# A hybrid attention and recurrence layer on one core: the 64-token tile projected with its high and low parts side by side, scores and softmax taken map by map, some decay distances moved to VectorE

## Chip, core and metric

One NeuronCore of a Trainium2 chip runs the whole program in one launch. The metric is device time in microseconds (us), the median of several executions; lower is better. The engines are named as the profile names them: PE (TensorE matmuls; PEld its weight loads), DVE (VectorE), ACT (ScalarE), POOL (GpSimd) and SP (which only issues DMAs).

## What is computed

One layer over 2048 prompt frames of a new stream and 64 next frames of a running one, 1024 features, float32:

```python
qa, ka, va, za, qr, fr, ir, zr = _project(_rmsnorm(hp, norm_g[l]), w_in[l])
oa = _diff_attn_blocked(q, k, v, lam, slopes)      # p1 - lam * p2, two softmax maps a head
h_p, orec = _rec_scan(rq, rk, rlf, rv)             # gated linear recurrence, 128x128 state a head
hp = hp + _merge(oa, orec, za, zr, subln_g[l], rec_norm_g[l], lam_init, w_out[l])
...
y_prompt = _rmsnorm(hp, final_g)
```

The same is done for the 64 sample frames, whose attention also sees 128 cached keys and whose recurrence starts from a given state. There are four attention heads, each with two maps (query and key halves of 64) and values of 128, and four recurrence heads of 128x128. In the recurrence the decay between two frames is the exponential of a difference of running sums of log gates (`cum`); it is formed for blocks of 128 frames in levels of halves (64, 32, 16, 8, 4 frames).

## The kernel before

The program is written by hand, engine by engine, with semaphores (`need` waits for one). There is no scheduler: each engine runs its instructions in the order in which its function writes them. The work goes head by head (h = 0 to 3), and in a head tile by tile (t = 0 to 16): tiles 0 to 15 are 128 prompt frames each, tile 16, called SAMPLE, holds the 64 sample frames in a tile of 128 columns. A float32 product is made of three single passes: high part of x by high part of w, high by low, low by high.

For a tile, PE runs `project` (lines 541 to 580): two halves of 512 columns, b = 1 first (recurrence columns), then b = 0 (attention columns), each of 8 steps kt of three 128x512 matmuls, which is 48 passes a tile; SAMPLE gets the same 48. Between the steps of tile t stands work of tile t - 1: the attention scores (`qk`, line 691, two matmuls a unit, one unit for each chunk of up to 512 keys and each map), the recurrence's scores (`rec_scores`, lines 594 to 602, before step kt = 2 of b = 0) and `transpose_recurrence` of tile t (lines 662 to 664, before kt = 6 of b = 0). Then `attend` (lines 632 to 641) turns the probabilities of t - 1 and multiplies them with the values.

ACT, for tile t: `recurrence_columns` (lines 861 to 868) reads half b = 1; `softmax_exp` of t - 1 (line 921) makes both maps' exponentials; `copy_recurrence` (893 to 895); `attention_columns` (845 to 853) reads half b = 0, with the copies of the turned probabilities (`copy_weights`, 882) woven in; `copy_qk`, `sum_squares`, `decay_exp` (930, the exponentials of the decay distances) and the gates. In tile SAMPLE it also rounds the next head's weights to their high parts (`split_weights`, 812).

DVE, for tile t: `recurrence_columns` (1138, 1139), `sum_scores` of t - 1 (1100, 1107), `combine` of t - 1 (1196 to 1199: first map minus lambda times second), `accumulate_decay` (1159: the running sum), `split_qk` (1127, 1117), and `biased_scores` of t (1176: takes scores from PSUM, adds the bias, keeps the maximum), which waits for the `qk` of PE in tile t + 1 and has `finish` (1147 to 1154) and `apply_decay` (1205, 1206: decayed keys) inside it. It runs in the order chunk by chunk, both maps of a chunk together, then one instruction for both negative maxima (1186). For a tile of one chunk, `apply_decay` comes at its end:

```python
                if len(chunks) == 1:
                    if before:
                        finish(*before)
                    if t < SAMPLE:
                        apply_decay(h, t)
```

POOL, for tile t: `exponents` (1408 to 1414, thirteen instructions for the decay distances, after DVE's running sum), `head_scales`, `apply_decay` (1382, 1387: decayed queries) and `gates` (1377, 1378); in tile SAMPLE first the low parts of the next head's weights, b = 1 (1333, eight pieces). The last part of the program (lines 713 to 755) multiplies with w_out and normalises; the change does not touch it.

## Time and profile before

| | |
|---|---|
| median of 3 runs | 1533.54 us (1533.01 to 1533.68) |
| profiled execution | 1533.85 us, span of its trace 1532.1 us |
| PE busy | 1478.3 us, 96% |
| ACT, DVE, POOL busy | 966.7, 876.6, 765.7 us |
| HBM | 102 GB/s over the span |

The profile is of one execution of 1533.85 us; the 1.75 us beside its span lie before the first and after the last instruction. It is 0.3 us above the median. PE's busy time counts matmuls from start to modelled end, and these overlap; where PE waits less than about 0.17 us for something, the view of waits shows nothing. The four heads take about 322 us each, the last part about 214 us.

### The profile page before, as it was taken

What the parts mean: (1) busy time and instruction counts of PE and PEld (TensorE: products, weight loads), DVE (VectorE), ACT (ScalarE), POOL (GpSimd) and SP (SyncE); (2) the same over time, 40 slices, a digit from 0 to 9 for tenths busy, and PEclk for the clock granted to TensorE, in tenths of its full rate; (3) what the DMA queues carried; (4) which work ended last, traced back from release to release, by engine and by line L of the source; (5) the groups of instructions that cost most, each with busy time, mean ns of one, the idle gap of its engine ahead of it and who ended that gap; (6) DMA issues with size and microseconds to landing.
All of it is one profiled execution on the core that took longest, in us unless ns stands there. A gap on an engine that the chain in (4) does not pass through costs nothing.

```text
span 1532.1 us, 26281 instructions
## 1 busy us (share of the span) xinstructions
PE 1478.3 (96%) x8156; PEld 1250.0 (82%) x8156; DVE 876.6 (57%) x2469; ACT 966.7 (63%) x2602; POOL 765.7 (50%) x1819
## 2 busy tenths in 40 slices
PE   5999999999999999999999999999999999899997
PEld 4788888878888888878888888778888888788886
DVE  5466666675555666575555666754555566632332
ACT  6777777787666666786666666866666767511111
POOL 7655665556545655575546655665554335400000
PEclk9999999999999999999999999999999999999999
DMA  8554333252442212114422212124322221244332
GB/s 263 162 166 155 124 125 114 73 145 74 144 141 71 71 67 70 43 66 145 128 86 70 69 67 69 65 65 141 128 70 69 70 68 40 82 143 146 123 123 68
DMA packets 100288, 157.31 MB, mean 103 GB/s; under 512 B 8576, under 2 KB 78592, under 8 KB 91456
## 3 DMA queue, kind: packets, MB, share of 16 engines
q1 hardware_dynamic: 100160, 155.75, 31.1%
q8 instruction: 62, 1.02, 0.3%
q14 instruction: 66, 0.54, 0.1%
HBM read 111.16 MB, written 44.56 MB: 102 GB/s over the span
## 4 chain that ended last, share of the span: by engine, by line
PE 82%; DVE 8%; ACT 3%; issue 3%; POOL 2%; SPq 1%; DMA 1%; DVEq 0%; POOLq 0%; ACTq 0%
PE pab L571 38%; PE qkb L691 8%; PE oar L641 8%; PE qkb L755 6%; PE pab L755 6%; PE qkb L598 4%; PE tb L632 4%; DVE scores L1176 2%; DVE masked L1107 1%; DVE kq L1206 1%; PE qkb L594 1%; PE oar L614 1%; PE tb L742 1%; PE oar L611 1%; PE oar L613 1%
## 5 line engine op out<-in xcount | busy, mean ns | idle before, releaser
L571 PE MATMUL pab<-w_hi,xr 128*128 128x512 f32 x2176 | 783.6, 403 | 10.1 <-DVE w_lo L1037 8.5
L571 PEld LDWEIGHTS pab<-w_hi,xr 128*128 128x128 f32 x2176 | 412.7, 190 | 90.4 <-issue 8.5
L571 PE MATMUL pab<-w_lo,xr 128*128 128x512 f32 x1088 | 427.2, 393 | 0.0
L1408 POOL TENSOR_TENSOR dd<-dd 128x64 f32<-128x64 f32 x340 | 103.9, 306 | 366.6 <-DVE dd L1159 366.3
L571 PEld LDWEIGHTS pab<-w_lo,xr 128*128 128x128 f32 x1088 | 207.0, 190 | 33.5
L1127 DVE TENSOR_TENSOR q<-tb,q 64x128 fp32r<-64x128 f32 x136 | 39.3, 289 | 287.9 <-ACT kp L901 287.0
L691 PE MATMUL qkb<-kp,q 128*128 128x512 f32 (+3 forms) x656 | 186.0, 365 | 8.1 <-DVE mxs L1176 6.4
L921 ACT ACTIVATE scores<-scores,nmx 128x128 f32<-128x128 f32 (+16 forms) x136 | 156.6, 1160 | 17.4 <-DVE nmx L1186 17.4
L691 PEld LDWEIGHTS qkb<-kp,q 128*128 128x128 f32 x656 | 118.5, 188 | 48.7 <-issue 16.3
L861 ACT ACTIVATE fb<-pab,nrs 128x256 f32<-128x256 f32 x68 | 32.3, 475 | 198.7 <-PE pab L571 198.6
L641 PE MATMUL oar<-vv,at 128*128 128x128 f32 x1104 | 152.4, 277 | 0.0
L641 PEld LDWEIGHTS oar<-vv,at 128*128 128x128 f32 x1104 | 136.4, 192 | 2.7 <-ACT at L882 0.9
L1176 DVE CUSTOM_DVE_ANT_0 scores<-qkb,bias,mxs 128x512 f32<-128x512 f32 (+2 forms) x192 | 121.4, 646 | 12.4 <-DVE mxs L1176 5.5
L1176 DVE CUSTOM_DVE_ANT_0 scores<-qkb,bias 128x512 f32<-128x512 f32 (+4 forms) x136 | 84.8, 625 | 73.2 <-PE qkb L691 73.0
L1409 POOL TENSOR_TENSOR dd<-dd 128x64 f32<-128x64 f32 x340 | 104.1, 306 | 0.0
L1387 POOL TENSOR_TENSOR kq<-qt,xx 128x64 f32<-128x64 f32 x340 | 103.5, 339 | 0.0
L882 ACT ACTIVATE at<-tb 128x512 f32<-128x512 f32 (+3 forms) x164 | 87.6, 534 | 23.4 <-PE tb L632 23.2
L1199 DVE SCALAR_TENSOR_TENSOR scores<-scores,cneg 128x512 f32<-128x512 f32 (+4 forms) x164 | 100.6, 662 | 2.4
L1107 DVE TENSOR_TENSOR masked<-masked 128x64 f32<-128x64 f32 x340 | 89.0, 262 | 11.7
L911 ACT ACTIVATE q<-tb 64x128 fp32r<-64x128 f32 x272 | 73.8, 271 | 28.3 <-PE tb L671 25.7
L1319 POOL TENSOR_SCALAR tms<-tsq 128x1 f32<-128x1 f32 x17 | 3.2, 191 | 175.2 <-ACT bias L988 90.2
L1206 DVE TENSOR_TENSOR kq<-kt_,xx 128x896 f32<-128x896 f32 x68 | 88.2, 1296 | 0.0
(161 smaller groups left out, 2834.3 us busy)
## 6 DMA issues: line engine op xcount, KB each, us to landing
xr<-xs SPq DMA_DIRECT2D x51, 1024.0 KB, 5.2
xs<-xr SPq DMA_DIRECT2D x17, 1024.0 KB, 5.0
w_raw<-in_w_in SPq DMA_DIRECT2D x48, 256.0 KB, 6.1
w_raw<-in_x_turned SPq DMA_DIRECT2D x17, 512.0 KB, 4.9
mix<-mx SPq DMA_DIRECT2D x68, 128.0 KB, 2.2
xr<-mix SPq DMA_DIRECT2D x17, 512.0 KB, 5.4
w_raw<-in_x_prompt SPq DMA_DIRECT2D x16, 512.0 KB, 4.2
scores<-in_x_prompt SPq DMA_DIRECT2D x16, 512.0 KB, 4.8
```

Of the source, the lines that this page charges most:

```text
L571: last = mm(pab[:, b, :], x, w[:, kt, 512 * b:512 * b + 512], start=(kt == 0 and part == 0 and w is w_hi), stop=(kt == KT - 1 and part == 1))
L641: last = mm(oar[:, 0, 0:VD], at[0:n, u % 2, b:b + P], vv[0:n, slot, :], start=(c == 0 and j == 0), stop=(c == len(chunks) - 1 and j == len ...
L691: last = mm(qkb[:, u % 2, 0:w], q2[:, m, part, :], kp[:, m, k0:k0 + w], start=(part == 0), stop=(part == 1))
L755: last = mm(bank[:, b, :], x, w[:, kt, 512 * b:512 * b + 512], start=(kt == 0 and part == 0 and w is w_hi), stop=(kt == KT - 1 and part == 1))
L921: last = F(scores[:, m, 0:n], scores[:, m, 0:n], ACT.Exp, bias=nmx[:, m:m + 1], scale=SCALE, accum_out=sums[:, m:m + 1])
L1107: summed = tt(late, late, level, ALU.add)
L1176: v.tensor_tensor_reduce(out=scores[:, m, off:off + w], in0=qkb[:, u % 2, 0:w], in1=bias[:, zero + off:zero + off + w], scale=1.0, scalar= ...
L1199: stt(scores[:, 0, off:off + w], scores[:, 1, off:off + w], cneg[:, 0:1], scores[:, 0, off:off + w], ALU.mult, ALU.add).then_inc(S["combin ...
L1206: tt(kl[:, :, :], kt_[:, :].unsqueeze(1).to_broadcast([P, NS, P]), xx[:, 0:NS, :], ALU.mult).then_inc(S["k_decayed"], 1)
L1387: last = g.tensor_tensor(ql[:, late:late + HP].rearrange("p (b r) -> p b r", r=s), *halves, ALU.mult)
L1408: g.tensor_tensor(o[:, :, 0, :], ref, c[:, :, 0, :], sub)
L1409: g.tensor_tensor(o[:, :, 1, :], c[:, :, 1, :], ref, sub)
```

## The change

1. In tile SAMPLE, x is stored with its 64 high columns beside its 64 low columns, in one 128-column tile. `project` then makes two passes a step (by w high and by w low), 32 in all; rows 0 to 63 of the result hold the high tokens' product, rows 64 to 127 the low tokens'. ACT copies the lower rows out (`copy_pair`), DVE adds them to the upper rows in PSUM (`fold_pair`), and only that addition signals the half as done.
2. The `qk` units go map by map (all chunks of map 0, then of map 1), with one negative maximum and one `softmax_exp` for each map; ACT makes map 0 before `recurrence_columns` and map 1 after it. Each reduction on DVE after a map's first waits for the one just before it. The step at which the first unit stands is later by one kt for tiles of 2 or 3 chunks.
3. In tiles of one chunk `apply_decay` on DVE comes before the scores.
4. `transpose_recurrence` stands before kt = 4 instead of kt = 6.
5. Five of the thirteen distance instructions (halves of 64 and 32, and the distance to the tile's end) move from POOL to DVE, right after the running sum; `decay_exp` waits for both.

```diff
@@ project
-                after = 2 if len(units) > 2 else 4
+                after = {2: 4, 4: 3, 6: 3}.get(len(units), 2)
...
-                    if b == 0 and kt == 6:
+                    if b == 0 and kt == 4:
                         transpose_recurrence(h, t, first)
...
-                    for part in range(2):
+                    for part in range(1 if t == SAMPLE else 2):
...
-                    if kt == KT - 1:
+                    if kt == KT - 1 and t == SAMPLE:
+                        last.then_inc(S["pair_done"], 1)
+                    elif kt == KT - 1:
                         last.then_inc(S[("proj_done", "proj_b")[b]], 1)
@@ qk_units
-                return [(c, m) for c in range(len(chunks_of(t))) for m in range(2)]
+                return [(c, m) for m in range(2) for c in range(len(chunks_of(t)))]
@@ scalar
+            def copy_pair(h, b):
+                need(act, h, "pair_done", 2 - b)
+                if b == 0:
+                    need(act, h, "proj_b", NT)
+                F(pair[0:DEC, :], pab[DEC:P, b, :], ACT.Copy).then_inc(S["pair_rows"], 1)
...
                     if t == SAMPLE:
-                        split_weights(h, 1, range(6))
+                        split_weights(h, 1, range(5))
+                    if before:
+                        softmax_exp(*before, 0)
+                    if t == SAMPLE:
+                        split_weights(h, 1, (5,))
+                        copy_pair(h, 1)
                     recurrence_columns(h, t)
-                    if t == SAMPLE:
-                        split_weights(h, 1, (6, 7))
                     if before:
-                        softmax_exp(*before)
+                        softmax_exp(*before, 1)
...
                     copy_recurrence(h, t)
                     if t == SAMPLE:
+                        copy_pair(h, 0)
+                        split_weights(h, 1, (6, 7))
                         split_weights(h, 0, (0, 1))
@@ vector
+            def fold_pair(h, b):
+                need(dve, h, "pair_rows", 2 - b)
+                tt(pab[0:DEC, b, :], pab[0:DEC, b, :], pair[0:DEC, :], ALU.add
+                   ).then_inc(S[("proj_done", "proj_b")[b]], 1)
@@ accumulate_decay
+                need(dve, h, "cum_ready", t + 1)
+                for j in WIDE:
...
+                    tt(o[:, :, 0, :], ref, c[:, :, 0, :], ALU.subtract)
+                    tt(o[:, :, 1, :], c[:, :, 1, :], ref, ALU.subtract)
+                tt(dd[:, 0, 0:n], cum[:, n - 1:n].to_broadcast([P, n]), cum[:, 0:n], ALU.subtract
+                   ).then_inc(S["dist_wide"], 1)
@@ biased_scores
-                if t == SAMPLE:
+                if len(chunks) == 1:
                     apply_decay(h, t)
...
+                for i, (m, c) in enumerate((m, c) for m in range(2) for c in range(len(chunks))):
...
+                    if c > 0:
+                        need(dve, h, "qk_free", u)
...
+                    if c == len(chunks) - 1:
+                        need(dve, h, "qk_free", u + 1)
+                        ts(nmx[:, m:m + 1], mxs[:, m, c:c + 1], -SCALE, None, ALU.mult).then_inc(S["neg_max"], 1)
+                    if i == 1 and len(chunks) > 1:
                         finish(*before)
+                    if i == 3:
                         apply_decay(h, t)
@@ head (vector)
+                    if t == SAMPLE:
+                        fold_pair(h, 1)
                     recurrence_columns(h, t)
                     if before:
                         sum_scores(*before)
                         combine(*before, h)
+                    if t == SAMPLE:
+                        fold_pair(h, 0)
```

How the order moves, at three places. First ACT in tile SAMPLE of head 1 (`w_hi` are the weights' high parts, `scores` the softmax of tile 15, `fb` to `ez` the recurrence columns, `pair` the copied lower rows). Before:

```order
L812 ACTIVATE w_hi<-w_raw 128x512 x6
L861 ACTIVATE fb<-pab,nrs 128x256
L862 ACTIVATE fb<-pab,xrs 128x128
L863 ACTIVATE fb<-fb 128x384
L864 ACTIVATE rc<-fb 128x384
L865 ACTIVATE vr<-pab,xrs 128x128
L867 ACTIVATE zz<-pab,xrs 128x128
L868 ACTIVATE ez<-pab,nrs 128x128
L812 ACTIVATE w_hi<-w_raw 128x512 x2
L921 ACTIVATE scores,sums<-scores,nmx 128x2048 x2
```

and now:

```order
L821 ACTIVATE w_hi<-w_raw 128x512 x5
L936 ACTIVATE scores,sums<-scores,nmx 128x2048
L821 ACTIVATE w_hi<-w_raw 128x512
L854 ACTIVATE pair<-pab 64x512
L877 ACTIVATE fb<-pab,nrs 128x256
L878 ACTIVATE fb<-pab,xrs 128x128
L879 ACTIVATE fb<-fb 128x384
L880 ACTIVATE rc<-fb 128x384
L881 ACTIVATE vr<-pab,xrs 128x128
L883 ACTIVATE zz<-pab,xrs 128x128
L884 ACTIVATE ez<-pab,nrs 128x128
L936 ACTIVATE scores,sums<-scores,nmx 128x2048
```

One exponential now stands ahead of the recurrence columns and one behind them, and the last two `w_hi` pieces have left this place. Second, DVE in the same tile, from the negative maximum of tile 15's scores (`nmx`) on; before:

```order
L1186 TENSOR_SCALAR nmx<-mxs 128x2
L1138 TENSOR_SCALAR rc<-rc 128x128
L1139 SCALAR_TENSOR_TENSOR nb<-pab,xrs,rc 128x128
L1100 TENSOR_TENSOR masked<-qkb,causal 128x256
L1107 TENSOR_TENSOR masked<-masked 128x64
```

and now:

```order
L1226 TENSOR_SCALAR nmx<-mxs 128x1
L1185 TENSOR_TENSOR pab<-pab,pair 64x512
L1163 TENSOR_SCALAR rc<-rc 128x128
L1164 SCALAR_TENSOR_TENSOR nb<-pab,xrs,rc 128x128
L1125 TENSOR_TENSOR masked<-qkb,causal 128x256
L1132 TENSOR_TENSOR masked<-masked 128x64
```

The addition for half b = 1 stands behind all scores of tile 15 and ahead of the recurrence; the one for b = 0 stands behind `combine`, further down. Third, DVE in a tile of one chunk (tile 2 of head 1; ISA rows are the scores' reductions, `mx` and `state` are `finish`, `kq` the decayed keys). Before:

```order
L1127 TENSOR_TENSOR q<-tb,q 64x128 x2
L1117 TENSOR_TENSOR kp<-tb,kp 64x128 x2
L1176 ISA scores,mxs<-qkb,bias 128x384
L1176 ISA mxs 128x1
L1176 ISA scores,mxs<-qkb,bias 128x384
L1176 ISA mxs 128x1
L1186 TENSOR_SCALAR nmx<-mxs 128x2
L1147 SCALAR_TENSOR_TENSOR mx<-oar,rsa,gate 128x128
L1153 SCALAR_TENSOR_TENSOR state<-state,total,oar 128x128
L1154 SCALAR_TENSOR_TENSOR mx<-oar,rs,gate 128x128
L1205 COPY total<-xx 128x1
L1206 TENSOR_TENSOR kq<-kt_,xx 128x896
```

and now:

```order
L1152 TENSOR_TENSOR q<-tb,q 64x128 x2
L1142 TENSOR_TENSOR kp<-tb,kp 64x128 x2
L1247 COPY total<-xx 128x1
L1248 TENSOR_TENSOR kq<-kt_,xx 128x896
L1219 ISA scores,mxs<-qkb,bias 128x384
L1219 ISA mxs 128x1
L1226 TENSOR_SCALAR nmx<-mxs 128x1
L1219 ISA scores,mxs<-qkb,bias 128x384
L1219 ISA mxs 128x1
L1226 TENSOR_SCALAR nmx<-mxs 128x1
L1172 SCALAR_TENSOR_TENSOR mx<-oar,rsa,gate 128x128
```

The decayed keys have moved from behind `finish` to ahead of the first score.

## Rows read from the trace of the kernel before

**Rows 1.** Page, part 1: busy us (share of the span) xinstructions

```profile
PE 1478.3 (96%) x8156; PEld 1250.0 (82%) x8156; DVE 876.6 (57%) x2469; ACT 966.7 (63%) x2602; POOL 765.7 (50%) x1819
```

**Rows 2.** Groups by line: names, shapes xcount | busy us, mean ns | idle before

```profile
L571 PE MATMUL pab<-w_hi,xr 128*128 128x512 f32 x2176 | 783.6, 403 | 10.1 <-DVE w_lo L1037 8.5 <-POOL w_lo L1333 1.6
...
L1127 DVE TENSOR_TENSOR q<-tb,q 64x128 fp32r<-64x128 f32 x136 | 39.3, 289 | 287.9 <-ACT kp L901 287.0
```

**Rows 3.** Chain that ended last, in order of time: start us, us, what

```profile
1277.98 2.77 PE pab L571 x12
```

**Rows 4.** SAMPLE of head 1: busy time PE PEld DVE ACT POOL, clock (1.00); PE timeline

```profile
643.65:669.77 26.12, 23.53 (x141) 19.64 (x139) 21.81 (x47) 22.75 (x53) 18.58 (x26) 1.00 0.18 59
...
653.80 1.37 PE L691 MATMUL qkb<-kp,q 128*128 128x512 f32 x4 [1.03 <-DVE mxs L1176]
...
663.28 1.29 PE L632 MATMUL tb<-ident,scores 128*128 128x128 f32 x8 [1.51 <-DVE scores L1199]
...
665.07 1.06 PE L641 MATMUL oar<-vv,at 128*128 128x128 f32 x8
```

**Rows 5.** Timeline of ACT in SAMPLE of head 1

```profile
651.67 0.48 ACT L861 ACTIVATE fb<-pab,nrs 128x256 f32<-128x256 f32 x1 [1.04 <-PE pab L571]
...
654.17 1.15 ACT L812 ACTIVATE w_hi<-w_raw 128x512 fp32r<-128x512 f32 x2
656.66 2.01 ACT L921 ACTIVATE scores<-scores,nmx 128x2048 f32<-128x2048 f32 x1 [1.34 <-DVE nmx L1186]
...
662.60 0.37 ACT L845 ACTIVATE qn<-pab,xrs 128x128 f32<-128x128 f32 x1
...
663.94 0.60 ACT L882 ACTIVATE at<-tb 128x512 f32<-128x512 f32 x1 [0.71 <-PE tb L632]
...
667.93 0.60 ACT L882 ACTIVATE at<-tb 128x512 f32<-128x512 f32 x1
```

**Rows 6.** Timeline of DVE in SAMPLE of head 1

```profile
654.72 0.75 DVE L1176 CUSTOM_DVE_ANT_0 scores<-qkb,bias,mxs 128x512 f32<-128x512 f32 x1 [0.40 <-PE qkb L691]
...
656.18 0.44 DVE L1186 TENSOR_SCALAR nmx<-mxs 128x2 f32<-128x2 f32 x1
...
657.38 1.86 DVE L1107 TENSOR_TENSOR masked<-masked 128x64 f32<-128x64 f32 x2
...
662.38 2.74 DVE L1199 SCALAR_TENSOR_TENSOR scores<-scores,cneg 128x512 f32<-128x512 f32 x4
...
666.57 1.99 DVE L1039 TENSOR_TENSOR w_lo<-w_raw,w_hi 128x512 fp32r<-128x512 f32 x3
```

**Rows 7.** Timeline of POOL in SAMPLE of head 1

```profile
650.73 10.94 POOL L1333 TENSOR_TENSOR w_lo<-w_raw,w_hi 128x512 fp32r<-128x512 f32 x8
...
666.74 1.26 POOL L1408 TENSOR_TENSOR dd<-dd 128x64 f32<-128x64 f32 x1 [5.06 <-DVE dd L1159]
```

**Rows 8.** Who waited for whom, PE: us in total, times, longest

```profile
PE qkb L594 <- DVE kq L1206: 5.3, 15, 0.7
```

**Rows 9.** Timeline of DVE and of POOL in tile 2 of head 2

```profile
710.85 0.41 DVE L1100 TENSOR_TENSOR masked<-qkb,causal 128x256 f32<-128x256 f32 x1
711.30 0.48 DVE L1107 TENSOR_TENSOR masked<-masked 128x64 f32<-128x64 f32 x2
...
712.75 0.16 DVE L1196 RECIPROCAL rsum<-sums 128x2 f32<-128x2 f32 x1
...
706.08 1.44 POOL L1387 TENSOR_TENSOR kq<-qt,xx 128x64 f32<-128x64 f32 x5
```

**Rows 10.** Tile 1 of head 0: PE and POOL timeline; a stretch's busy times, its clock 0.80

```profile
45.29 0.77 PE L594 MATMUL qkb<-kq 128*128 128x128 f32 x2 [3.08 <-issue]
...
41.93 3.25 POOL L1387 TENSOR_TENSOR kq<-qt,xx 128x64 f32<-128x64 f32 x5
...
34.00:52.00 18.00, 14.44 (x60) 12.07 (x61) 10.13 (x26) 10.06 (x29) 12.23 (x26) 0.80 0.35 126
```

**Rows 11.** Timeline of ACT in tile 0 of head 2

```profile
679.78 0.37 ACT L867 ACTIVATE zz<-pab,xrs 128x128 f32<-128x128 f32 x1 [1.69 <-POOL gate L1378]
```

More of the change, by code:

```diff
@@ L44 @@
 NX = NS + 2
+WIDE = (0, 1)
 HP = P // 2
@@ L284, in build @@
                 t_use["cache", t] = len(t_use)
-            for c in range(len(chunks_of(t))):
-                for m in range(2):
+            for m in range(2):
+                for c in range(len(chunks_of(t))):
                     qk_use["qk", t, c, m] = len(qk_use)
                     qk_index[t, c, m] = len(qk_index)
+            for c in range(len(chunks_of(t))):
                 at_index[t, c] = len(at_index)
@@ L572, in project @@
                                       start=(kt == 0 and part == 0 and w is w_hi),
-                                      stop=(kt == KT - 1 and part == 1))
+                                      stop=(kt == KT - 1 and (part == 1 or t == SAMPLE and w is w_lo)))
                     if t == SAMPLE and kt < KT - 1:
@@ L915, in copy_qk, with softmax_exp @@
                     high_keys(t_use["cache", t], 0, CACHE_SLOT * P)
-            def softmax_exp(h, t):
+            def softmax_exp(h, t, m):
                 n = keys_of(t)[1]
-                need(act, h, "neg_max", t + 1)
-                for m in range(2):
-                    last = F(scores[:, m, 0:n], scores[:, m, 0:n], ACT.Exp, bias=nmx[:, m:m + 1], scale=SCALE,
-                             accum_out=sums[:, m:m + 1])
-                last.then_inc(S["prob_ready"], 1)
+                need(act, h, "neg_max", 2 * t + m + 1)
+                F(scores[:, m, 0:n], scores[:, m, 0:n], ACT.Exp, bias=nmx[:, m:m + 1], scale=SCALE,
+                  accum_out=sums[:, m:m + 1]).then_inc(S["prob_ready"], 1)
             def decay_exp(h, t):
                 need(act, h, "dist_ready", t + 1)
+                need(act, h, "dist_wide", t + 1)
                 if t > 0 or not (isinstance(h, int) and h == 0):
@@ L994, in _ @@
                 head(h, False)
-            softmax_exp(HEADS - 1, SAMPLE)
+            for m in range(2):
+                softmax_exp(HEADS - 1, SAMPLE, m)
             epi_hi(0, 1)
@@ L1162, in biased_scores @@
+                tt(dd[:, 0, 0:n], cum[:, n - 1:n].to_broadcast([P, n]), cum[:, 0:n], ALU.subtract
+                   ).then_inc(S["dist_wide"], 1)
             def biased_scores(h, t, before):
                 chunks = chunks_of(t)
-                if t == SAMPLE:
+                if len(chunks) == 1:
                     apply_decay(h, t)
                 zero = SEQ - P - P * (t if t < PT else 1)
-                for c, (_, w, off) in enumerate(chunks):
-                    for m in range(2):
-                        u = qk_use["qk", t, c, m]
-                        need(dve, h, "qk_done", qk_index[t, c, m] + 1)
-                        if c > 0:
-                            need(dve, h, "qk_free", u - 1)
-                        apart(dve)
-                        v.tensor_tensor_reduce(
-                            out=scores[:, m, off:off + w], in0=qkb[:, u % 2, 0:w],
-                            in1=bias[:, zero + off:zero + off + w], scale=1.0,
-                            scalar=(mxs[:, m, c - 1:c] if c else -3e38), op0=ALU.add, op1=ALU.max,
-                            accum_out=mxs[:, m, c:c + 1]).then_inc(S["qk_free"], 1)
-                    if c == 0 and len(chunks) > 1:
@@ new lines, in biased_scores @@
+                for i, (m, c) in enumerate((m, c) for m in range(2) for c in range(len(chunks))):
+                    _, w, off = chunks[c]
+                    u = qk_use["qk", t, c, m]
+                    need(dve, h, "qk_done", qk_index[t, c, m] + 1)
+                    if c > 0:
+                        need(dve, h, "qk_free", u)
+                    apart(dve)
+                    v.tensor_tensor_reduce(
+                        out=scores[:, m, off:off + w], in0=qkb[:, u % 2, 0:w],
+                        in1=bias[:, zero + off:zero + off + w], scale=1.0,
+                        scalar=(mxs[:, m, c - 1:c] if c else -3e38), op0=ALU.add, op1=ALU.max,
+                        accum_out=mxs[:, m, c:c + 1]).then_inc(S["qk_free"], 1)
+                    if c == len(chunks) - 1:
+                        need(dve, h, "qk_free", u + 1)
+                        ts(nmx[:, m:m + 1], mxs[:, m, c:c + 1], -SCALE, None, ALU.mult).then_inc(S["neg_max"], 1)
+                    if i == 1 and len(chunks) > 1:
@@ L1189, in biased_scores @@
                         finish(*before)
-                    if t < SAMPLE:
-                        apply_decay(h, t)
             def combine(h, t, body):
-                need(dve, h, "prob_ready", t + 1)
+                need(dve, h, "prob_ready", 2 * t + 2)
                 link(body, v.reciprocal(rsum[:, :], sums[:, :]))
```

32 lines of the change are left out of this document (22 added, 10 removed).

## The prediction

> **What bounds the kernel now.** I read the page's busy times first: PE is busy for 96% of the span, no other engine for more than 63% [rows 1], so the question at each place is whether PE waits there. Then the pitch of its matmuls: twelve passes of `project` in a row take 2.77 us, 0.23 us each [rows 3], so a prompt tile is PE-bound and work taken off DVE, ACT or POOL there gains nothing by itself. Last the places where PE does wait, which are few: in tile SAMPLE 1.03 us for the scores' reductions and 1.51 us for `combine` [rows 4]; in the tiles of one chunk, for the decayed keys, 5.3 us shown in 15 waits [rows 8]; and 3.08 us in tile 1 of head 0 [rows 10]. SAMPLE of head 1 takes 26.12 us from its first pass to the next head's, and PE works 23.53 of them [rows 4]. The change takes work off PE in just this tile, where PE is held up by others, and so each part has to be walked along the chain that holds it.
>
> **The 32 passes.** 16 passes a head go, 16 x 0.23 = 3.7 us, 14.7 us in all. Do they come off the end?
>
> Half b = 1 loses 8 passes, 1.8 us. In it stand the score units of tile 15, and PE already waits 1.03 us for DVE before the last two [rows 4]. Eight reductions, `finish` and `apply_decay` set that pace, and none of them gets shorter: the wait grows by the 1.8 us. What DVE gains is its own wait for PE, 0.40 us [rows 6], and a start some 0.2 us earlier; what it loses is a semaphore's turn between reductions of a map. I take the scores' end 0.5 us earlier, at 655.7 instead of 656.2 [rows 6]; bounds 1.0 earlier and 0.5 later.
>
> Before, ACT had read half b = 1 by then, from 651.67 to 654.17, 2.5 us [rows 5]. Now it cannot: the addition of this half stands on DVE behind the scores. No row shows an addition of 64x512 in PSUM; the three 128x512 subtractions took 1.99 us, 0.66 each [rows 6], the 128x256 product out of PSUM 0.41 [rows 9]; I take 0.7, nearest to the first since 512 columns are read. The copy by ACT (0.6 by the 128x512 copy [rows 5]) is hidden, it runs while DVE is at the scores. So: addition done at 656.4, recurrence columns 659.0, then side by side the second map's exponential on ACT, 2.0 us [rows 5], to 661.1, and on DVE the turned columns' inputs (0.6) and `sum_scores`. That one gets faster: from 657.4 to 661.9 it took 4.5 us beside POOL's eight w_lo pieces of 1.37 us each [rows 6, 7], where in tile 2 it takes 1.9, 710.85 to 712.75, with POOL at rest [rows 9]. Six pieces end at 658.9 now, the last two come later; so 659.6 + 1.9 = 661.5, and `combine`'s four products run from 662.0, 0.4 us earlier than the 662.38 of before, 2.7 us [rows 6].
>
> There the second addition comes in. Before, ACT read half b = 0 from 662.60 while DVE was at `combine`, and its copies of the turned probabilities followed as they came [rows 5]. Now `qn` has to wait until DVE has added this half, behind `combine`: 664.6 + 0.7 = 665.3. From `qn` to the start of the last copy ACT took 5.33 us, 0.71 of it waiting [rows 5], so 4.6 of work: 669.95, copy 0.5, the last eight products of PE 0.9 and some 0.1 of transposes, next head at 671.45. It was 669.77 [rows 4]. **SAMPLE gets longer by 1.7 us**, 6.8 us over four heads, though PE does 3.7 us less in it. The first products with the values show it: 667.0 instead of 665.07 [rows 4]. Bounds: 0.7 with the scores ending a microsecond earlier, 4.2 with the collision below.
>
> **Map by map, and transposes two steps earlier.** In tiles of two to four chunks PE's order holds the same work. The first exponential ahead of the recurrence columns delays these by at most its own 2.0 us [rows 5], and the transposes are now due 6 passes (1.4 us) earlier; by the rows of DVE and ACT that stays just covered by the passes between. If it does not, each 0.1 us in 11 tiles of 4 heads is 4.4 us. I take 0, bounds -3 and +5. In tile 0 of heads 1 to 3 it is not covered: there ACT's columns wait 1.69 us for POOL's gate until 679.78 [rows 11], which nothing here moves, so the transposes now stand before the wait instead of behind it: +0.6 us each, 1.8 us.
>
> **Decayed keys before the scores.** In tiles 1 to 4 of each head PE waits for `kq` on DVE, which stood behind both scores and `finish`. The 15 waits show 5.3 us [rows 8]; each hides another 0.17, as a matmul is modelled 0.40 long [rows 2] at a pitch of 0.23: 5.3 + 15 x 0.17 = 7.9 us. Next late is POOL's `kq` of the queries, 707.5 in tile 2 of head 2 [rows 9], a microsecond ahead of PE's need there. **-7.9 us**, bounds -9 and 0.
>
> **Head 0's first tiles.** In tile 1 PE waits 3.08 us for POOL's `kq`, five instructions in 3.25 us where they take 1.44 in a later tile [rows 9, 10]: DVE's work lies beside them. With `apply_decay` first, most of DVE's rounding of x falls behind them, 1.2 us earlier; PE arrives 1.6 us later (six more passes behind the late transposes of tile 0); the wait nearly goes, and with it the matmuls at 1.2 GHz that followed it in a stretch of granted clock 0.80. -3.5 us, bounds -5 and +2.
>
> **Distances on DVE.** Five short instructions a tile, some 1.3 us, lie in DVE's idle time before `split_qk`, 287.9 us over 68 tiles, 4.2 a tile [rows 2]. 0; were that cover gone, up to 1.3 us a tile. POOL gains time that nobody waits for.
>
> **Sum**, against 1533.85 us of the profiled execution (0.3 above the median): +6.8 + 1.8 + 0 - 7.9 - 3.5 = -2.8, so **1531.1 us**. A measurement of this kernel tells about 0.2% (3.1 us) from no change; the forecast lies 2.4 us under the median, at that edge, and its own range is 1525 to 1537.
>
> **Rivals.**
> *The passes come off in full.* If the additions were off the chain, because the scores or `combine` end two microseconds earlier than I walk them, SAMPLE would lose 3.7 us instead of gaining 1.7: 1531.1 - 21.6 = 1509.5; half way, 1520. For it: PE is the bound nearly everywhere [rows 1]. Against: the two waits of rows 4 stand in this very tile.
> *POOL's last pieces collide with `combine`: slower.* The two w_lo pieces that moved become ready at about 663.5, while DVE combines. If POOL gets in between two products, each piece holds DVE for up to 1.27 us, as the sums went at 0.93 us each instead of 0.24 [rows 6, 9], and the addition, `qn` and all behind move by 2.5: 4 x 2.5 = 10, **1541.1 us**. It decides if a piece starts before the third product. Against: the three subtractions behind each other took their usual 0.66 while POOL's short instruction beside them stretched to 1.26 [rows 6, 7]. The Trainium skill (SBUF — State Buffer, Who interferes with whom) has it that a DVE instruction with two SBUF inputs and a GpSimd one that reads SBUF exclude each other for a whole instruction and that the order of issue decides who waits; the rows agree, and leave open who is first here.
> *The clock falls in SAMPLE.* PE would idle some 2.5 us before the transposes (from about 657 to 659.6). The idle of 3.08 us in head 0 stands in a stretch of granted clock 0.80 [rows 10], part of it at 1.2 GHz; that of 1.51 us left it at 1.00 [rows 4]. The slow passes lose 0.2 us each, some 1.7 us as far as they are not hidden: 4 x 1.7 = 6.8, 1537.9. The Trainium skill (TensorE: Matmul & The Clock Gate, What's actually happening) says that the array's default is the low clock and that activity releases it; an idle between the two measured ones is not shown by any row.
> *The early decay does nothing:* PE's wait only turns into one for POOL or for the scores, now later on DVE. 1531.1 + 7.9 = 1539.0.
>
> **How the numbers follow.** Forecast 0.55, full saving or much of it 0.17, collision 0.13, clock 0.08, early decay 0.07. The forecast's own range, 1525 to 1537, cuts at 1530.5: I give 0.27 of its 0.55 to faster, 0.25 to the same, 0.03 to slower. The saving adds 0.17 to faster; the collision 0.13, the clock 0.05 and the decay 0.06 to slower, the rest (0.04) to the same: 0.44, 0.29, 0.27. The range reaches half way into the full saving and just short of the collision's time: 1515 to 1540.
>
> **What would show it.** Right: SAMPLE of head 1 at 27 to 28.5 us with more PE idle than before, its first values product waiting for ACT's copy and that for `pab` of DVE; `combine` beginning as early as before or a little earlier; no wait of L594's successor for `kq` of DVE. Wrong: SAMPLE at 23 us (the first rival), products of `combine` longer than 0.7 us each (the second), a granted clock under 1.00 in SAMPLE (the third), waits for POOL's `kq` in tiles 1 to 4 (the fourth), or new waits before the turned columns in tiles 5 to 15.

## The result, and the profile after

The changed kernel takes 1555.59 us (median of four runs, 1553.78 to 1556.13), the kernel before 1533.28 in the same comparison: ratio 1.0147, 95% interval 1.0134 to 1.0161. It is slower by 22 us; the forecast was 1531.1, the range ended at 1540. The profiled execution took 1553.78 us, its span is 1552.1, 20 us above that of before. The other three executions took 1555.5 to 1556.1 us, at a granted clock of 0.987 over the span where the profiled one had 0.992, so the tables below, which go by profiled executions, show some 2 us less than the median.

Where the 20 us lie, in us per group of tiles, each tile counted from its first pass of `project` to the next tile's (four heads summed; SAMPLE up to the next head's first pass or the last part):

| | head 0, tiles 0, 1 | tile 0 | tiles 1-4 | 5-8 | 9-12 | 13-15 | SAMPLE |
|---|---|---|---|---|---|---|---|
| before | 46.9 | 48.8 | 239.3 | 281.6 | 315.5 | 269.3 | 108.1 |
| after, difference | -3.4 | +1.6 | -7.0 | +6.0 | +4.1 | +3.9 | +14.3 |
| predicted | -3.5 | +1.8 | -7.9 | 0 | 0 | 0 | +6.8 |

The first three columns came out near the forecast; SAMPLE and tiles 5 to 15, the tiles with scores of two to four chunks, did not. PE's busy time fell [rows 1], as 64 passes fewer must make it; the span grew. First the page's busy times:

```profile
PE 1473.5 (95%) x8092; PEld 1237.2 (80%) x8092; DVE 961.7 (62%) x2885; ACT 974.9 (63%) x2610; POOL 679.2 (44%) x1479
```

SAMPLE, the four heads as windows (length, then busy time of PE, PEld, DVE, ACT, POOL, then PE's granted clock, then the DMA's share and GB/s; before, head 1: [rows 4]):

```profile
321.90:351.81 29.91, 22.56 (x124) 17.75 (x123) 22.83 (x55) 24.16 (x55) 19.59 (x27) 0.94 0.33 106
650.26:679.71 29.45, 21.30 (x125) 16.48 (x123) 23.09 (x55) 23.79 (x55) 20.01 (x27) 1.00 0.16 50
977.51:1006.93 29.42, 22.31 (x124) 17.68 (x123) 22.92 (x55) 23.79 (x55) 19.57 (x27) 0.94 0.16 52
1304.21:1337.81 33.60, 23.54 (x132) 18.68 (x130) 26.00 (x64) 27.63 (x68) 19.88 (x29) 0.95 0.11 38
```

Head 1, timeline of PE, then DVE, ACT and POOL, to be held against [rows 4 to 7]:

```profile
667.11 0.30 PE L667 MATMUL tb<-ident,nb 128*128 128x128 f32 x1 [2.13 <-DVE nb L1164]
...
674.79 1.16 PE L646 MATMUL oar<-vv,at 128*128 128x128 f32 x8 [2.70 <-ACT at L898]
```

```profile
661.30 0.75 DVE L1219 CUSTOM_DVE_ANT_0 scores<-qkb,bias,mxs 128x512 f32<-128x512 f32 x1 [0.17 <-issue]
...
662.24 0.75 DVE L1219 CUSTOM_DVE_ANT_0 scores<-qkb,bias,mxs 128x512 f32<-128x512 f32 x1 [0.17 <-DVE mxs L1219]
...
663.03 0.15 DVE L1226 TENSOR_SCALAR nmx<-mxs 128x1 f32<-128x1 f32 x1
663.10 0.68 DVE L1185 TENSOR_TENSOR pab<-pab,pair 64x512 f32<-64x512 f32 x1
...
669.22 3.75 DVE L1241 SCALAR_TENSOR_TENSOR scores<-scores,cneg 128x512 f32<-128x512 f32 x4
672.90 0.68 DVE L1185 TENSOR_TENSOR pab<-pab,pair 64x512 f32<-64x512 f32 x1
```

```profile
663.82 0.48 ACT L877 ACTIVATE fb<-pab,nrs 128x256 f32<-128x256 f32 x1 [3.09 <-DVE pab L1185]
...
673.62 0.37 ACT L861 ACTIVATE qn<-pab,xrs 128x128 f32<-128x128 f32 x1 [1.43 <-DVE pab L1185]
```

```profile
670.71 3.39 POOL L1379 TENSOR_TENSOR w_lo<-w_raw,w_hi 128x512 fp32r<-128x512 f32 x2 [5.05 <-ACT w_hi L821]
```

The chain is the one that was walked: scores, addition, columns, `combine`, addition, `qn`, values, with PE idle before the transposes (2.13 us) and the values (2.70). Two sizes differ. The scores end (`nmx`) 12.77 us after the tile's start, where [rows 6] gave 12.53 and I took 0.5 less, since reductions of a map now follow each other every 0.93 us, each waiting 0.17 for the one ahead. And `combine` takes 3.75 us instead of 2.74 [rows 6], with POOL's two pieces starting inside it: the mechanism of the collision rival, at less than half its price.

In the tiles of more chunks, head 2's tile 8 shows one pattern, DVE first, then PE:

```profile
813.98 0.69 DVE L1219 CUSTOM_DVE_ANT_0 scores<-qkb,bias 128x512 f32<-128x512 f32 x1 [1.11 <-PE qkb L696]
...
818.64 1.08 DVE L1248 TENSOR_TENSOR kq<-kt_,xx 128x896 f32<-128x896 f32 x1
```

```profile
819.77 0.49 PE L599 MATMUL qkb<-kq 128*128 128x128 f32 x2 [0.55 <-DVE kq L1248]
```

The wait for the decayed keys that left the tiles of one chunk [rows 8] has come back here, in tiles 6 to 8 of every head and, as far as the view shows, in no other. The same tile of before:

```profile
804.84 0.69 DVE L1176 CUSTOM_DVE_ANT_0 scores<-qkb,bias 128x512 f32<-128x512 f32 x1 [0.45 <-PE qkb L691]
...
809.01 1.52 DVE L1206 TENSOR_TENSOR kq<-kt_,xx 128x896 f32<-128x896 f32 x1
```

Its first pass was at 801.85 (after: 810.32), so DVE's first reduction moved from 2.99 to 3.66 us after the start and the end of `kq` from 8.68 to 9.40. In the view of waits PE waits for the keys nearly as long as before, 4.6 us against 5.3 [rows 8]; the second line is for tiles 9 to 12:

```profile
PE qkb L599 <- DVE kq L1248: 4.6, 12, 0.7
...
PE qkb L599 <- DVE mxs L1219: 1.1, 4, 0.6
```

In tiles 13 to 15 it is another wait: PE's score units wait for a buffer that a reduction has to free, 4.8 us in 16 waits where the kernel before had 2.5 in 11. In tile 14 of head 2 the unit starts 10.36 us after the tile's first pass, before 10.17; after, then before:

```profile
941.68 0.48 PE L696 MATMUL qkb<-kp,q 128*128 128x256 f32 x2 [0.29 <-DVE mxs L1219]
```

```profile
931.01 0.48 PE L691 MATMUL qkb<-kp,q 128*128 128x256 f32 x2 [0.20 <-DVE mxs L1176]
```

In tiles 9 to 12 the recurrence's scores wait four times for such a buffer, 1.1 us; the rest of the 4.1 us there stands in no wait that the view shows.

### The profile page after: what moved, and what is told of

Same layout as the page of the kernel before. It is cut to its first block and busy times, and to the rows that moved or that the text cites. A ratio compares the mean times of both kernels' runs of the same rounds, so it can differ in the third digit from the quotient of the medians.

```text
span 1552.1 us, 26309 instructions
## 1 busy us (share of the span) xinstructions
PE 1473.5 (95%) x8092; PEld 1237.2 (80%) x8092; DVE 961.7 (62%) x2885; ACT 974.9 (63%) x2610; POOL 679.2 (44%) x1479
## 5 line engine op out<-in xcount | busy, mean ns | idle before, releaser
L574 PE MATMUL pab<-w_hi,xr 128*128 128x512 f32 x2112 | 764.4, 404 | 10.4 <-DVE w_lo L1062 8.8
L574 PEld LDWEIGHTS pab<-w_hi,xr 128*128 128x128 f32 x2112 | 401.8, 190 | 88.5 <-issue 8.8
L1455 POOL TENSOR_TENSOR dd<-dd 128x64 f32<-128x64 f32 x204 | 67.1, 329 | 327.0 <-DVE dd L1190 326.8
L696 PE MATMUL qkb<-kp,q 128*128 128x512 f32 (+2 forms) x656 | 186.3, 365 | 16.0 <-DVE mxs L1219 13.9
L1219 DVE CUSTOM_DVE_ANT_0 scores<-qkb,bias,mxs 128x512 f32<-128x512 f32 (+3 forms) x192 | 124.6, 649 | 36.8 <-PE qkb L696 18.4
L1440 POOL TENSOR_SCALAR ms<-ssq 128x2 f32<-128x2 f32 x68 | 13.1, 193 | 243.6 <-ACT junk L904 243.6
L898 ACT ACTIVATE at<-tb 128x512 f32<-128x512 f32 (+3 forms) x164 | 88.1, 537 | 19.6 <-PE tb L637 19.5
L861 ACT ACTIVATE qn<-pab,xrs 128x128 f32<-128x128 f32 x68 | 25.0, 368 | 115.1 <-PE pab L574 113.6
L603 PE MATMUL qkb<-kq 128*128 128x64 f32 x680 | 85.3, 271 | 0.0
L1132 DVE TENSOR_TENSOR masked<-masked 128x64 f32<-128x64 f32 x340 | 76.6, 225 | 11.7
L1248 DVE TENSOR_TENSOR kq<-kt_,xx 128x896 f32<-128x896 f32 x68 | 83.4, 1227 | 0.0
```

The lines of the kernel that those rows point to most:

```text
L574: last = mm(pab[:, b, :], x, w[:, kt, 512 * b:512 * b + 512], start=(kt == 0 and part == 0 and w is w_hi), stop=(kt == KT - 1 and (part == ...
L603: last = mm(qkb[:, u % 2, c0:c0 + HP], kl[:, 2 + j, :], ql[:, late:late + HP], start=True, stop=True)
L696: last = mm(qkb[:, u % 2, 0:w], q2[:, m, part, :], kp[:, m, k0:k0 + w], start=(part == 0), stop=(part == 1))
L898: F(at[:, u % 2, 0:w], tb[:, u % 2, 0:w], ACT.Copy).then_inc(S["t_evac"], 1)
L1132: summed = tt(late, late, level, ALU.add)
L1219: v.tensor_tensor_reduce(out=scores[:, m, off:off + w], in0=qkb[:, u % 2, 0:w], in1=bias[:, zero + off:zero + off + w], scale=1.0, scalar= ...
```

## The experiments

Ratios are to the kernel before, timed beside it on the same chip. The tables give differences to the table's first row above, in us of the profiled execution.

**Four parts taken apart.** (1) Before, with the early decay alone:

```diff
-                if t == SAMPLE:
+                if len(chunks) == 1:
                     apply_decay(h, t)
...
-                    if t < SAMPLE:
-                        apply_decay(h, t)
```

> The kernel before, with one edit: in every tile whose scores are one chunk the decayed keys are made before the scores' reductions. Theory: this part alone gave the 7 us that tiles 1 to 4 lost in the changed kernel, so 1533.3 - 7 = 1526 us, or 1523 if the 3.4 us of head 0's first two tiles come from it as well. Rival: the wait goes only together with the transposes due two steps earlier; then 1530 to 1533.

(2) After, with 48 passes in SAMPLE:

```diff
-                    for part in range(1 if t == SAMPLE else 2):
+                    for part in range(2):
...
-                        copy_pair(h, 1)
...
-                        fold_pair(h, 1)
...
```

> The changed kernel, with tile SAMPLE in 48 passes again: no pair copies, no additions, everything else as changed. Theory: the additions and the two chains behind them cost SAMPLE its 14.3 us, so 1555.6 - 14.3 = 1541 us and SAMPLE of head 1 at about 26 us. Rival: the scores of tile 15 map by map, which lie in the same stretch, hold SAMPLE up whatever its passes: 1550 or more, SAMPLE at 28.5 or more.

(3) After, with scores and exponentials chunk by chunk:

```diff
-                return [(c, m) for m in range(2) for c in range(len(chunks_of(t)))]
+                return [(c, m) for c in range(len(chunks_of(t))) for m in range(2)]
...
```

> The changed kernel, with scores and exponentials chunk by chunk again (one negation of both maxima, both exponentials behind the recurrence columns, the old table for when the score units begin); 32 passes, early decay, transposes two steps earlier and distances on VectorE stay. Theory: the order by maps cost tiles 5 to 15 their 14.0 us, so 1541 to 1542 us, and less by up to 4 us if SAMPLE's scores end sooner. Rival: the transposes two steps earlier cost tiles 5 to 15 the time; then 1553 to 1556.

(4) After, with the old table:

```diff
-                after = {2: 4, 4: 3, 6: 3}.get(len(units), 2)
+                after = 2 if len(units) > 2 else 4
```

> The changed kernel, with only the old table for when the score units begin: two steps into the pass loop in tiles of two and three chunks, where the change has three. Theory: the later start is what makes the decayed keys late in tiles 5 to 12, which lost 10.1 us; most of it comes back, 1546 to 1550 us. Rival: the reductions of one map, each of which waits for the one before, set the pace; TensorE then waits for free score buffers instead and the time stays at 1553 to 1557.

| | ratio, interval | h0 T0,1 | T0 | T1-4 | T5-8 | T9-12 | T13-15 | SAMPLE |
|---|---|---|---|---|---|---|---|---|
| (1) | 0.9951 (0.9937-0.9964) | -2.0 | 0.0 | -5.4 | 0.0 | 0.0 | -0.2 | 0.0 |
| (2) | 1.0027 (1.0018-1.0036) | -3.6 | +1.9 | -6.4 | +6.0 | +4.1 | +3.5 | -2.2 |
| (3) | 1.0071 (1.0057-1.0084) | -3.8 | +1.3 | -6.5 | 0.0 | +0.2 | +0.3 | +17.4 |
| (4) | 1.0095 (1.0080-1.0111) | -3.3 | +1.6 | -7.0 | +1.2 | +0.6 | +3.9 | +15.5 |

The early decay pays by itself. With 48 passes all of SAMPLE's loss goes, and 2.2 us more, so the order by maps shortens SAMPLE and the 32 passes lengthen it; (3) says the same from the other side. The order by maps, with its later table, cost tiles 5 to 15 13.5 of their 14.0 us, 8.4 of them through the table alone: in (4) tiles 5 to 12 fell from +10.1 to +1.8. The transposes two steps earlier cost these tiles nothing, since (3) still has them.

**Two edits to SAMPLE, the transposes, and the turns.** (5) After, with POOL's last pieces late; (6) after, with the first addition behind the sixth reduction; (7) before, with early decay and early transposes except in tile 0; (8) run (4), with reductions that don't wait for the one ahead:

```diff
@@ (5) POOL
-                        split_weights(h, 1, range(KT))
+                        split_weights(h, 1, range(6))
                     exponents(h, t)
+                    if t == SAMPLE:
+                        split_weights(h, 1, (6, 7))
@@ (6) DVE, biased_scores; copy_pair(h, 1) on ACT ahead of softmax_exp 0
+                    if i == 5 and t == SAMPLE - 1:
+                        fold_pair(h, 1)
@@ (7) PE
-                    if b == 0 and kt == 6:
+                    if b == 0 and kt == (6 if t == 0 else 4):
...
@@ (8) DVE
-                    if c > 0:
-                        need(dve, h, "qk_free", u)
+                    if c > 1:
+                        need(dve, h, "qk_free", u - 1)
...
-                        scalar=(mxs[:, m, c - 1:c] if c else -3e38),
+                        scalar=(mxs[:, m, c - 2:c - 1] if c > 1 else -3e38),
...
```

> The changed kernel, with GpSimd's last two w_lo pieces behind its distances of tile SAMPLE, so that they run after VectorE's four products of combine. Theory: beside these pieces the products took 3.75 us where they took 2.74 before; without them 2.7 again, and 1 us a head, 4 us in all, comes off (ratio to the kernel before 1.012 instead of 1.0147). Rival: the stretch of the products has another cause or something else holds the end; then the products stay at 3.7, or the ratio at 1.0147.

> The changed kernel, with the copy of the pair of half b = 1 ahead of the first exponential, and the addition after the sixth of the eight reductions of tile 15 instead of behind all eight. Theory: ScalarE's 3.09 us of waiting for the addition is on the chain; its columns start 2 us earlier and SAMPLE loses 1 to 2 us a head, 4 to 8 in all (ratio 1.009 to 1.012). Rival: the second map's exponential, which now waits for scores that end 0.7 us later, and combine behind it hold the end; then at most 1 us in all comes off.

> The kernel before, with the decayed keys before the scores in tiles of one chunk, and the turned columns' transposes two steps earlier in all tiles but tile 0. Theory: beside the early decay alone (ratio 0.9951) the earlier transposes give tiles 1 to 4 another 1.6 us and head 0's first tiles 1.4, and tiles 5 to 15 lose nothing by them: 0.993. Rival: that extra came from the distances on VectorE; then 0.995.

> The changed kernel with the old table for when the score units begin (1.0095), and each reduction of a map started from the maximum of the one before the last instead of the last, so that no reduction waits for the one ahead of it; the last step takes the larger of two maxima. Theory: the turns between reductions are what tiles 13 to 15 and what is left in 5 to 12 lost, 3.9 + 1.8 us, and they end SAMPLE's scores 0.7 us a head sooner: 1.005 to 1.007, tiles 13 to 15 as before the change. Rival: the first map's exponential ahead of ScalarE's columns is what costs these tiles; then 1.009 or more, and SAMPLE alone moves.

| | ratio, interval | h0 T0,1 | T0 | T1-4 | T5-8 | T9-12 | T13-15 | SAMPLE |
|---|---|---|---|---|---|---|---|---|
| (5) | 1.0114 (1.0096-1.0133) | -3.2 | +1.5 | -6.4 | +6.0 | +4.6 | +3.8 | +13.6 |
| (6) | 1.0137 (1.0120-1.0154) | -3.0 | +1.5 | -6.4 | +5.9 | +4.9 | +3.7 | +13.8 |
| (7) | 0.9952 (0.9936-0.9969) | -0.5 | 0.0 | -6.9 | +0.2 | 0.0 | -0.1 | 0.0 |
| (8) | 1.0029 (1.0015-1.0042) | -3.4 | +1.5 | -7.2 | +0.4 | +0.2 | -1.9 | +13.5 |

(8) beat its forecast: tiles 13 to 15 went from +3.9 to -1.9, so the turns between reductions were all their loss. (7) gave tiles 1 to 4 1.5 us beyond (1), where 1.6 was forecast, but its head 0 gave 1.5 back, and the total stayed at (1)'s: the rival's ratio, though not for its reason. (5) and (6) did locally what they should, and in their profiled executions SAMPLE hardly moved. That of (5) is its slowest, 1553.63 of 1549.57 to 1553.63 us, with a granted clock of 0.83 in head 0; by the ratio (5) gave back about 5 us, where it expected 4, and (6), by overlapping intervals, nothing clear. In (5) `combine` is back at its length; in (6) ACT's wait is halved:

```profile
670.70 2.74 DVE L1241 SCALAR_TENSOR_TENSOR scores<-scores,cneg 128x512 f32<-128x512 f32 x4
```

```profile
661.50 0.47 ACT L877 ACTIVATE fb<-pab,nrs 128x256 f32<-128x256 f32 x1 [1.50 <-DVE pab L1183]
```

Behind it, in (6), the values began 23.56 us after the tile's start instead of 24.53, and then ran at half pace, eight in 2.08 us where [rows 4] and the trace of after have 1.06 and 1.16:

```profile
673.57 2.08 PE L646 MATMUL oar<-vv,at 128*128 128x128 f32 x8 [2.70 <-ACT at L898]
```

In (8) too SAMPLE stayed, at +13.5, though in head 1 its scores ended 11.16 us after the tile's start instead of 12.77 and `combine` took 2.74 us, its POOL pieces coming behind it. There PE's passes ran at 1.2 GHz (granted clock 0.60 from 656 to 660), ACT's second copy waited for them, and `qn`, which stands behind that copy and four `w_hi` pieces, began 1.1 us after the addition had ended:

```profile
660.93 0.59 ACT L854 ACTIVATE pair<-pab 64x512 f32<-64x512 f32 x1 [2.04 <-PE pab L574]
```

So a new theory: PE's waits let its clock fall, and the slow matmuls eat the gain.

**The clock.** (9) both edits of (5) and (6); (10) the same, and PE filled in its waits; (15) after, with the filling alone:

```diff
+            def fill(count):
+                for _ in range(count):
+                    mm(oar[:, 0, 128:512], q2[:, 0, 0, :], kp[:, 0, 0:384], start=True, stop=True)
...
```

> The changed kernel with both of the last edits to SAMPLE: GpSimd's last two w_lo pieces behind its distances, and the first addition after the sixth reduction. Each alone did in the trace what it was made for (combine at 2.74 us; ScalarE's wait for the addition 1.50 instead of 3.09), yet SAMPLE stayed at 28.5 to 30.7 us, with a granted clock of 0.83 to 0.95 in most heads. Theory: TensorE's idle stretches in SAMPLE make its clock fall and the slow matmuls eat what the chain gained, so also here the clock is under 1.00 in most heads, SAMPLE at 28 to 29.5, ratio 1.010 to 1.013. Rival: the two edits only count together; then 2.2 us a head, SAMPLE at 27.2, ratio 1.009, whatever the clock.

> As the run with both edits, and TensorE kept busy in its three long waits of SAMPLE by matmuls of 128x384 whose result nobody reads: 8 before the seventh score unit, 5 before the turned columns' transposes, 9 before the first values product, together less than the waits. Theory: the granted clock stays at 1.00 in SAMPLE of all heads and the 2.2 us a head of the two edits show: SAMPLE at 27 to 27.6 in heads 0 to 2, ratio 1.008 to 1.010, below the run without them. Rival: the clock costs nothing at the end, and what holds it is a chain of ScalarE and VectorE; then the same as the run without them, or longer by the matmuls that run past the waits.

> The changed kernel with the filling matmuls alone: 8 of 128x384 before the seventh score unit, 11 before the turned columns' transposes, 13 before the first values product. Theory: the granted clock stays at 1.00 in SAMPLE; as the profiled execution took 29.4 us there at 1.00 and at 0.94 alike, that gives back only what the executions with a lower clock lose, 1 to 3 us of the 22: ratio 1.0130 to 1.0140. Rival: the clock is the larger part of SAMPLE's 14.3 us; then 1.010 or less.

The filling stands before the seventh score unit, the turned columns' transposes and the first values product. Ratios: (9) 1.0092 (1.0077 to 1.0107), (10) 1.0080 (1.0066 to 1.0093), (15) 1.0125 (1.0108 to 1.0142). SAMPLE is +8.3, +5.8 and +13.4. Heads 0 to 2 of (9), then of (10), as windows:

```profile
322.60:350.27 27.67, 21.68 (x124) 16.47 (x123) 22.93 (x55) 24.13 (x55) 17.52 (x26) 1.00 0.35 112
648.54:678.75 30.21, 25.27 (x124) 20.78 (x123) 23.73 (x55) 23.93 (x55) 19.05 (x27) 0.83 0.21 71
976.74:1004.18 27.44, 22.51 (x124) 17.87 (x123) 22.78 (x55) 23.77 (x55) 17.41 (x26) 0.94 0.19 55
```

```profile
321.63:349.35 27.72, 25.52 (x147) 20.26 (x145) 22.97 (x55) 24.16 (x55) 17.56 (x26) 1.00 0.34 105
647.74:675.27 27.53, 25.40 (x146) 20.27 (x145) 22.86 (x55) 23.80 (x55) 17.49 (x26) 1.00 0.17 54
973.07:1000.60 27.53, 25.46 (x147) 20.29 (x145) 22.86 (x55) 23.81 (x55) 17.49 (x26) 1.00 0.18 55
```

With PE busy in its waits the clock stays at 1.00 in every head, and SAMPLE is 27.5 to 27.7 us in heads 0 to 2. In (9) a head at 0.94 lasts as long: by the timeline its slow matmuls lie at 988 to 991, ahead of PE's wait for `combine`. The head at 0.83 is slow at the values too, at 674 to 677, with nothing behind them to wait for, and lasts 2.7 us longer than in (10). The Trainium skill (TensorE: Matmul & The Clock Gate, What's actually happening) has the low clock as the default and activity as what releases it; these windows agree, with activity that is of no use to anybody. But the clock is the smaller part: (15) keeps 13.4 of SAMPLE's 14.3 us at 1.00. My theory for (9) was half wrong: the two edits did move the end, by 6.0 us of SAMPLE (14.3 to 8.3), in spite of the head at 0.83. How the ratios of (9) and (10), or of (15) and the change, part cannot be said from times alone, since their intervals overlap; the windows tell it.

**What the 32 passes are worth.** (14) Before, with the 32 passes alone, in its own chunk order; (11) all that had paid, with 48 passes: run (2) with the edits of (4) and (8) and tile 0's transposes back in heads 1 to 3; (12) the same with 32 passes, (5), (6) and filling; (13) run (11) with (5).

> The kernel before with the 32 passes, pair copies and additions alone; nothing else of the change. Theory: as with the chunk order in the changed kernel, the scores of tile 15 end late, the additions stand behind them, and the clock falls: SAMPLE at 30 to 31.5 us in heads 0 to 2, 15 to 18 us more in all, ratio 1.010 to 1.012. Rival: the sum of the prediction, which held 6.8 us for SAMPLE: 1.0045.

> All that has paid so far, with 48 passes: the changed kernel without the pair of halves, with the old table, reductions that do not wait for each other, and the transposes of tile 0 of heads 1 to 3 where they were. Theory, by the sums of the runs so far against the kernel before: head 0's first tiles -3.4, tiles 1 to 4 -7, tiles 5 to 12 +0.6, 13 to 15 -1.9, SAMPLE -2.2 to -5: -13.5 to -16 us, ratio 0.9895 to 0.991, faster than both kernels. Rival: with 48 passes the scores of tile 15 are not what holds SAMPLE, and it gains no more than 2.2: 0.992 or more.

> As the run with all that has paid and 48 passes, but with the 32 passes, the two edits to SAMPLE and the filling matmuls (5, 5 and 9). Theory: the two additions and what waits for them keep SAMPLE at 26.3 to 27.5 us, above the 25 or less of 48 passes, so 0.993 to 0.996 and slower than that run. Rival: with both waits gone and the clock held, TensorE's 16 passes fewer show at last: SAMPLE under 25 and a ratio below 0.990.

> The run with all that had paid and 48 passes, which missed its forecast because SAMPLE took 26.4 to 27.9 us there, with GpSimd's last two w_lo pieces behind its distances. Theory: in that run the scores ended 0.6 us sooner, so that the small instruction for cneg (1.34 us instead of 0.22) and then the products of combine fell beside these pieces, and TensorE waited 2.12 us for the first product; with the pieces late the wait and the slow clock behind it go: SAMPLE at 24.5 to 25.4, ratio 0.988 to 0.991. Rival: the reductions that do not wait for each other delay something else in SAMPLE; then it stays at 26 or more, ratio 0.9945 or more.

| | ratio, interval | h0 T0,1 | T0 | T1-4 | T5-8 | T9-12 | T13-15 | SAMPLE |
|---|---|---|---|---|---|---|---|---|
| (14) | 1.0133 (1.0116-1.0150) | -0.6 | +0.1 | -0.5 | +0.2 | 0.0 | -0.2 | +19.6 |
| (11) | 0.9956 (0.9943-0.9970) | -3.4 | +0.1 | -6.9 | +0.3 | 0.0 | -1.9 | +3.9 |
| (12) | 0.9936 (0.9922-0.9949) | -2.9 | +0.3 | -7.7 | +0.3 | 0.0 | -1.9 | +1.3 |
| (13) | 0.9908 (0.9892-0.9925) | -3.0 | +1.8 | -6.3 | +0.2 | +0.1 | -2.0 | -6.1 |

Alone, the 32 passes cost 19.6 us in SAMPLE, above the 15 to 18 expected. In chunk order both exponentials stand behind the addition, POOL's last two pieces come beside `combine` here too (3.75 us), PE's waits grow, and the clock is at 0.84 in heads 1 and 2; what each of these costs was not parted. First head 1's window, then its PE:

```profile
647.33:678.61 31.28, 23.94 (x124) 19.40 (x123) 21.35 (x49) 23.95 (x55) 21.05 (x32) 0.84 0.19 66
```

```profile
663.23 0.30 PE L665 MATMUL tb<-ident,nb 128*128 128x128 f32 x1 [1.69 <-DVE nb L1158]
...
667.63 1.94 PE L635 MATMUL tb<-ident,scores 128*128 128x128 f32 x8 [2.97 <-DVE scores L1224]
```

Run (11) missed: SAMPLE was 26.4 to 27.9 us in heads 0 to 2 where run (2) had 25.4. In head 1 its scores ended 0.3 us sooner, so ACT's `w_hi` and POOL's piece behind it came 0.35 us sooner after the tile's start, right on the start of `cneg`, one column wide and 0.22 us long elsewhere. DVE, then POOL, then PE:

```profile
656.07 1.34 DVE L1228 SCALAR_TENSOR_TENSOR cneg<-sums,rsum,lam 128x1 f32<-128x1 f32 x1
657.44 3.71 DVE L1230 SCALAR_TENSOR_TENSOR scores<-scores,cneg 128x512 f32<-128x512 f32 x4
```

```profile
656.09 2.52 POOL L1364 TENSOR_TENSOR w_lo<-w_raw,w_hi 128x512 fp32r<-128x512 f32 x2 [1.26 <-ACT w_hi L815]
```

```profile
659.31 1.29 PE L635 MATMUL tb<-ident,scores 128*128 128x128 f32 x8 [1.96 <-DVE scores L1230]
```

In (2) the pieces began behind `cneg`. The four products took even longer there, and ended as late after the tile's start (21.7 and 21.8 us), but the first began at 16.95 us instead of 18.05, and PE starts with the first:

```profile
662.66 4.78 DVE L1229 SCALAR_TENSOR_TENSOR scores<-scores,cneg 128x512 f32<-128x512 f32 x4
```

With the pieces late (13) `cneg` is 0.22 us, the products 2.74, no slow clock, and SAMPLE shorter than in any other run. Windows of heads 0 and 1:

```profile
318.73:343.25 24.52, 23.66 (x140) 19.66 (x139) 21.34 (x53) 22.93 (x53) 16.08 (x25) 1.00 0.42 132
637.38:661.68 24.30, 23.45 (x141) 19.65 (x139) 21.09 (x53) 22.73 (x53) 15.97 (x25) 1.00 0.18 56
```

PE is busy 23.5 of its 24.3 us there. This version takes 1517.75 us and beats both kernels: the one before by 0.9%, the changed one by 2.4% (0.9908 / 1.0147). With 32 passes and all remedies (12) SAMPLE is 26.4, 2.1 us a head longer, though PE has 16 passes less to do (and 19 filling matmuls in its waits). The intervals of (12) and (13) just overlap, so that 48 passes do better than 32 is told by the windows. In (13) the late pieces cost heads 1 to 3 some 0.6 us each in tile 0 (+1.8), which is left as it is; in (12), which has them too behind a longer SAMPLE, tile 0 is at +0.3.

## Why the prediction was wrong

The forecast had 2.8 us less than before, the profiled execution has 20 more. Of the 22.8 us between them 14.0 lie in tiles 5 to 15, 7.5 in SAMPLE and 1.3 in everything else.

**SAMPLE, +1.7 a head predicted, +3.3 measured** (heads 1 and 2: 26.1 to 29.4). The mechanism was right: the additions stand on the chain, and passes taken off PE give nothing. Two sizes were wrong. "I take the scores' end 0.5 us earlier" failed: it came 0.24 later than before, 0.74 off; I had named the turn between reductions and then charged 0.1 us for it (0.40 and 0.2 gained, 0.5 taken), though there are six at 0.17 us and more each in a tile of four chunks. And the collision, which I made a rival at 2.5 us a head, is part of the forecast's own case: products 1.0 us longer. Together these are 1.75 us, and `qn` came 1.7 us later than in my walk, the next head 1.65. Even my bound for SAMPLE with the collision, 4.2 us a head, held; the range for the sum did not take it in. What was as I priced it: the addition 0.68 (0.7 taken), the copy 0.59 (0.6), `sum_scores` 1.9 once POOL rests. The remedies bear both out at the high clock: (5) and (6) together bring heads 1 and 2 from 29.4 (15) to 27.5 (10), which does not part the collision from the earlier addition; without the turns, (12), it is 26.4. Of my signs of being wrong two showed, products of `combine` at 0.94 us each and a granted clock under 1.00.

**The clock** was a rival at 6.8 us. It does fall in SAMPLE (0.94 in heads 0 and 2, 0.95 in head 3), and in the profiled execution costs about 0.9 us by (15). It weighs more where the chain gets shorter, as in (8) and (9); (14) was not tried with filling.

**Tiles 5 to 15, 0 predicted, -3 to +5 as bounds, +14.0 measured.** This step failed altogether. I weighed the first exponential and the earlier transposes against the passes between, and these were indeed covered: the transposes by (3) and (7), the exponential by (8), which keeps it. What I did not walk is DVE's own line: the table starts the score units one step later in tiles of two and three chunks (8.4 us by (4)), and the reductions wait for each other in all of them (by (8) against (4), 5.8 us in tiles 13 to 15 and 1.2 in tiles 5 to 12). What PE waits for then differs from tile to tile: in tiles 6 to 8 the decayed keys, queued behind four reductions, in tiles 13 to 15 a score buffer. There was no cover for it. In tile 8 PE comes to the keys 8.90 us after the tile's start, and `kq` had ended at 8.68 in the kernel before: 0.2 us, against the 0.7 by which it now ends later.

**Tiles 1 to 4, -7.9 predicted, -7.0 measured:** near, and partly by luck: the early decay gives 5.4 of it (1), about the 5.3 that the waits show and not the 2.6 hidden ones that I added, and the earlier transposes, which I had not priced in these tiles, another 1.5 (7).

**Tile 0 of heads 1 to 3, +1.8 predicted, +1.6 measured:** right. With the transposes back behind the gate's wait it is 0.0 in (7) and +0.1 in (11).

**Head 0, -3.5 predicted, -3.4 measured,** for half of the reason given, so the nearness is partly luck. PE's wait fell from 3.08 to 0.61 us and the stretch's clock rose from 0.80 to 0.98 [rows 10]; PE, POOL and the window after:

```profile
45.02 0.46 PE L599 MATMUL qkb<-kq 128*128 128x128 f32 x2 [0.61 <-issue]
...
41.59 3.33 POOL L1433 TENSOR_TENSOR kq<-qt,xx 128x64 f32<-128x64 f32 x5
...
34.00:52.00 18.00, 16.33 (x83) 13.03 (x82) 12.94 (x35) 12.09 (x36) 13.35 (x27) 0.98 0.36 126
```

But POOL's five instructions still take 3.33 us and end only 0.26 us sooner, where I had 1.2; what went is mostly that PE arrives later, at 44.41 instead of 42.21. Head 0 gave 2.0 in (1) and 0.5 in (7), and which part of the change makes the rest was not tried.

**Distances on DVE:** 0 in (3), which keeps them, in tiles 5 to 12; not tried alone.

## What to carry to other kernels

Taking work off the busiest engine pays only where that engine is not waiting: in SAMPLE PE did 3.7 us less a head and the tile got longer, because the cheaper form put two more hand-overs on a chain of other engines that already ended last. When an order is changed, walk the queue of the engine that is waited for, instruction by instruction with the turns between them, in every kind of tile, and not only the engine that waits: 0.3 us a tile with no slack became 14 us in 44 tiles. And an edit that removes a wait may first show nothing, because a slower clock or the next collision takes its place; look at the place before dropping it.
